# A second buffer for the matrix-memory heads' weights, and the next head's weights ahead of this head's norm

**Profiler page.** One profiled execution on the slowest core, in us unless ns is written; L12 is line 12 of the kernel. 1 busy time (PEld: TensorE's weight loads), 2 busy tenths in 40 slices (PEclk: granted clock), 3 DMA queues, 4 the chain that ended last, 5 costly groups with the idle time before them and its releaser, 6 DMA issues.

```text
span 1208.5 us, 22109 instructions
## 1 busy us (share of the span) xinstructions
PE 1175.1 (97%) x8462; PEld 1115.4 (92%) x8462; DVE 929.2 (77%) x1398; ACT 636.5 (53%) x1247; POOL 96.1 (8%) x128
## 2 busy tenths in 40 slices
PE   8999999999999999999989999999999999999997
PEld 7999999999999799999966779979999999999986
DVE  7998999899989834634347662278989999899986
ACT  6665655565556433132256543345665655565565
POOL 2000000000000003614035001100000000000000
PEclk9999999999999999999999999999999999999999
DMA  8225224324224422323310101222143233223232
GB/s 262 72 69 140 71 80 131 97 62 121 78 86 146 105 53 70 86 62 88 89 39 15 40 1 36 83 102 71 53 131 98 79 98 105 87 88 105 88 131 79
DMA packets 162821, 105.62 MB, mean 87 GB/s; under 512 B 16983, under 2 KB 160428, under 8 KB 162208
## 3 DMA queue, kind: packets, MB, share of 16 engines
q1 hardware_dynamic: 161344, 101.50, 28.9%
q0 software_dynamic: 1360, 2.74, 0.8%
q10 hardware_dynamic: 16, 0.00, 0.0%
HBM read 95.95 MB, written 8.28 MB: 86 GB/s over the span
## 4 chain that ended last, share of the span: by engine, by line
PE 86%; DVE 7%; issue 2%; ACT 2%; DMA 1%; POOL 0%; DVEq 0%; SPq 0%; ACTq 0%; POOLq 0%
PE PS L639 52%; PE PS L392 17%; PE PS L681 4%; PE PS L2315 2%; PE PS L2272 2%; PE PS L410 2%; PE PS L2301 1%; DMA RAWP<-in_ff_w_up 1%; PE PS L1975 1%; PE PS L424 1%; PE PS L1619 1%; ACT WQ_HI L740 1%; PE PS L437 1%; DVE SB L787 1%; DVE DW L2137 1%
## 5 line engine op out<-in xcount | busy, mean ns | idle before, releaser
L639 PE MATMUL PS<-HHI,WQ_HI 128*128 128x288 f32 x1120 | 331.4, 296 | 0.0
L639 PE MATMUL PS<-HLO,WQ_HI 128*128 128x288 f32 x1120 | 330.4, 295 | 0.0
L639 PE MATMUL PS<-HHI,WQ_LO 128*128 128x288 f32 x1120 | 329.4, 294 | 0.0
L740 ACT ACTIVATE WQ_HI<-SB 128x512 fp32r<-128x512 f32 (+2 forms) x288 | 163.9, 571 | 103.3 <-DVE SB L787 49.8
L639 PEld LDWEIGHTS PS<-HHI,WQ_LO 128*128 128x128 f32 x1120 | 210.9, 188 | 0.0
L639 PEld LDWEIGHTS PS<-HLO,WQ_HI 128*128 128x128 f32 x1120 | 210.2, 188 | 0.0
L639 PEld LDWEIGHTS PS<-HHI,WQ_HI 128*128 128x128 f32 x1120 | 209.9, 187 | 0.2 <-issue 0.2
L639 PE MATMUL PS<-UHI,WQ_HI 128*128 128x288 f32 x616 | 183.7, 298 | 7.5 <-DVE ULO L853 2.9
L639 PE MATMUL PS<-ULO,WQ_HI 128*128 128x288 f32 x616 | 181.5, 295 | 0.0
L639 PE MATMUL PS<-UHI,WQ_LO 128*128 128x288 f32 x616 | 181.3, 294 | 0.0
L740 ACT ACTIVATE WQ_HI<-RAWP 128x512 fp32r<-128x512 f32 (+2 forms) x216 | 121.7, 563 | 31.2 <-PE PS L639 23.4
(11 more groups left out here) (386 smaller groups left out, 2146.4 us busy)
## 6 DMA issues: line engine op xcount, KB each, us to landing
RAWP<-in_ff_w_gate SPq DMA_DIRECT2D x44, 512.0 KB, 4.0
RAWP<-in_ff_w_up SPq DMA_DIRECT2D x44, 512.0 KB, 5.3
RAWP<-in_ff_w_down SPq DMA_DIRECT2D x24, 768.0 KB, 4.4
RAW<-in_w_in SPq DMA_DIRECT2D x21, 512.0 KB, 3.8
x_spill<-X SPq DMA_DIRECT2D x2, 2304.0 KB, 8.3
XOLD<-x_spill SPq DMA_DIRECT2D x2, 2304.0 KB, 9.5
RAWP<-in_ff_w_down SPq DMA_DIRECT2D x8, 512.0 KB, 3.5
RAW<-in_w_out SPq DMA_DIRECT2D x8, 512.0 KB, 4.0
```

The source lines that it names most:

```text
L639: last = nc.tensor.matmul(PS[:, bank, 0:HT], w, h, start=i in (P1, P7, P2) and k == 0 and s == 0, stop=k == n - 1 and s == 2, skip_group_c ...
L740: nc.scalar.activation(wide(WQ_HI[:, i], n), src, ACT.Copy).then_inc(f["w_hi"].sem, 1)
```

**Timings so far.**

- median of three executions: 1210.55 us (1208.45 to 1211.15)
- the profiled execution, its time: 1210.54 us
- its span in the profile: 1208.5 us
- TensorE busy: 1175.1 us (97%)
- VectorE busy: 929.2 us (77%)
- ScalarE busy: 636.5 us (53%)
- GpSimd busy: 96.1 us (8%)
- granted TensorE clock, mean: 0.997

**Computes.**

```python
log_d = jnp.where(causal, b[..., :, None] - b[..., None, :] + ig[..., None, :], -jnp.inf)
m_t = jnp.maximum(log_carry, jnp.max(log_d, axis=-1))
d = jnp.exp(log_d - m_t[..., None])
s = jnp.einsum('bhtd,bshd->bhts', q, k) * d
num = jnp.einsum('bhts,bshd->bhtd', s, v) + w_carry[..., None] * jnp.einsum('bhvk,bthk->bhtv', C, q)
den = jnp.sum(s, axis=-1) + w_carry * jnp.einsum('bhk,bthk->bht', n, q)
den = jnp.maximum(jnp.abs(den), jnp.exp(-m_t))
h = jnp.moveaxis(num / den[..., None], 1, 2)
...
h_m = rms_norm(h_m.astype(x.dtype), m_head_g) * jax.nn.sigmoid(mo)
```

**Patch.** The odd heads get a tile of their own, `DW_ODD`, laid over the rows of `PJ2` that held the values. The wait of `args(h)` for the outputs of head h-1 becomes a wait for those of head h-2. ScalarE takes the exponentials of head h+1 before it copies the outputs of head h. VectorE makes weights(h+1) directly behind args(h+1), ahead of all of norm(h). The row of maxima of head 2 goes to `RB` and is loaded earlier. `MA_HI` and `MB_HI` change places in memory.

```diff
+        MA_HI = place("MA_HI", [P, MH, T], F32R, offset=u_at)
+        MB_HI = place("MB_HI", [P, MH, T], F32R, offset=u_at + 8 * ROW)
+        DW_ODD = place("DW_ODD", [P, 1344], offset=u_at + 8 * ROW)
...
-            return (RB[:], PAIR[:, 0], PJ2[:, 2], PJ2[:, 3])[h]
+            return (RB[:], PAIR[:, 0], RB[:], PJ2[:, 3])[h]
+
+        def dw_of(h):
+
+            return DW_ODD if h % 2 else DW
...
             for h in range(MH):
+                if h + 1 < MH:
+                    exponentials(h + 1)
                 act.wait_ge(m2["o_T"], h + 1)
...
                 nc.scalar.activation(HN[:], OS[:, :, 0:P], ACT.Square).then_inc(m2["sq"], 1)
-                if h + 1 < MH:
-                    exponentials(h + 1)
-                else:
+                if h + 1 == MH:
...
-                if h:
-                    dve.wait_ge(m2["o_T"], h)
-                    dve.wait_ge(m2["wgt"], 2 * h)
+                if h == 1:
+                    dve.wait_ge(m2["v_T"], TT)
+                elif h:
+                    dve.wait_ge(m2["o_T"], h - 1)
+                    dve.wait_ge(m2["wgt"], 2 * h - 2)
...
                 if h + 1 < MH:
                     args(h + 1)
+                    weights(h + 1)
                 else:
                     head_maxima(dve, 0)
...
                 nc.vector.tensor_tensor(S5[:, 2], S5[:, 2], S5[:, 1], ALU.mult).then_inc(m2["var"], 1)
-                if h + 1 < MH:
-                    weights(h + 1)
-                else:
+                if h + 1 == MH:
                     turned(dve, 0, True)
...
                 if h == 0:
+                    pool.wait_ge(m2["arg"], 2)
+                    pool.wait_ge(m2["we"], 1)
+                    maxima_in(2)
                     pool.wait_ge(m2["v_T"], TT)
-                    maxima_in(2)
                     maxima_in(3)
```

More of the change, by code:

```diff
@@ L283, in build @@
         assert at[0] <= h_at + 16 * ROW
-        MA_HI = place("MA_HI", [P, MH, T], F32R, offset=u_at + 8 * ROW)
+        MA_HI = place("MA_HI", [P, MH, T], F32R, offset=u_at)
         MA_LO = place("MA_LO", [P, MH, T], F32R, offset=u_at + 4 * ROW)
-        MB_HI = place("MB_HI", [P, MH, T], F32R, offset=u_at)
+        MB_HI = place("MB_HI", [P, MH, T], F32R, offset=u_at + 8 * ROW)
+        DW_ODD = place("DW_ODD", [P, 1344], offset=u_at + 8 * ROW)
+        assert 1344 * 4 <= 3 * ROW
         MB_LO = place("MB_LO", [P, MH, T], F32R, offset=u_at + 12 * ROW)
@@ L1974, in outputs @@
                     for i in range(j + 1):
-                        nc.tensor.matmul(dst, DW[:, DOFF[i] + (j - i) * P:DOFF[i] + (j - i + 1) * P], VT[:, i, h, :],
+                        nc.tensor.matmul(dst, dw_of(h)[:, DOFF[i] + (j - i) * P:DOFF[i] + (j - i + 1) * P], VT[:, i, h, :],
                                          start=i == 0, stop=i == j)
@@ L1979, in outputs @@
                 dst = PS[0:DEC, 6, VP:2 * VP]
-                nc.tensor.matmul(dst, DW[0:DEC, DOFF[4]:DOFF[4] + DEC], VT[0:DEC, 4, h, :], start=True, stop=False)
+                nc.tensor.matmul(dst, dw_of(h)[0:DEC, DOFF[4]:DOFF[4] + DEC], VT[0:DEC, 4, h, :], start=True, stop=False)
                 pe.wait_ge(m2["qw"], h + 1)
@@ L2051, in exponentials @@
             def exponentials(h):
+                dw = dw_of(h)
                 act.wait_ge(m2["arg"], 2 * h + 1)
-                nc.scalar.activation(DW[:, 0:SEQ], DW[:, 0:SEQ], ACT.Exp).then_inc(m2["dexp"], 1)
+                nc.scalar.activation(dw[:, 0:SEQ], dw[:, 0:SEQ], ACT.Exp).then_inc(m2["dexp"], 1)
                 act.wait_ge(m2["arg"], 2 * h + 2)
-                nc.scalar.activation(DW[:, SEQ:1280], DW[:, SEQ:1280], ACT.Exp)
-                nc.scalar.activation(DW[0:DEC, 1280:1344], DW[0:DEC, 1280:1344], ACT.Exp).then_inc(m2["dexp"], 1)
+                nc.scalar.activation(dw[:, SEQ:1280], dw[:, SEQ:1280], ACT.Exp)
+                nc.scalar.activation(dw[0:DEC, 1280:1344], dw[0:DEC, 1280:1344], ACT.Exp).then_inc(m2["dexp"], 1)
             nc.scalar.activation(WARM[:], EPSC[:], ACT.Exp)
@@ L2126, in args @@
             def args(h):
-                nb = nb_of(h)
+                nb, dw = nb_of(h), dw_of(h)
                 dve.wait_ge(m2["nb"], h + 1)
-                if h:
-                    dve.wait_ge(m2["o_T"], h)
-                    dve.wait_ge(m2["wgt"], 2 * h)
+                if h == 1:
[3 more added lines that the diff above has]
+                    dve.wait_ge(m2["wgt"], 2 * h - 2)
                 nc.vector.tensor_tensor(carried_q(h), PJ1[:, h, SEQ:T], carry(h), ALU.mult).then_inc(m2["qw"], 1)
@@ L2135, in args @@
                     end = SEQ if i < 4 else T
-                    last = nc.vector.tensor_scalar(DW[0:n, DOFF[i]:DOFF[i] + DLEN[i]], nb[0:n, c:end],
+                    last = nc.vector.tensor_scalar(dw[0:n, DOFF[i]:DOFF[i] + DLEN[i]], nb[0:n, c:end],
                                                    GC[0:n, i, h:h + 1], 0.0, ALU.add, ALU.min)
@@ L2142, in weights @@
             def weights(h):
+                dw = dw_of(h)
                 dve.wait_ge(m2["s_T"], h + 1)
                 dve.wait_ge(m2["tri"], 2 * h + 1)
-                nc.vector.tensor_tensor(DW[:, 0:SEQ], DW[:, 0:SEQ], PSF[:, 0:SEQ], ALU.mult).then_inc(m2["wgt"], 1)
+                nc.vector.tensor_tensor(dw[:, 0:SEQ], dw[:, 0:SEQ], PSF[:, 0:SEQ], ALU.mult).then_inc(m2["wgt"], 1)
                 dve.wait_ge(m2["tri"], 2 * h + 2)
-                nc.vector.tensor_tensor(DW[:, SEQ:1280], DW[:, SEQ:1280], PSF[:, SEQ:1280], ALU.mult)
-                nc.vector.tensor_tensor(DW[0:DEC, 1280:1344], DW[0:DEC, 1280:1344], PSF[0:DEC, 1280:1344],
+                nc.vector.tensor_tensor(dw[:, SEQ:1280], dw[:, SEQ:1280], PSF[:, SEQ:1280], ALU.mult)
+                nc.vector.tensor_tensor(dw[0:DEC, 1280:1344], dw[0:DEC, 1280:1344], PSF[0:DEC, 1280:1344],
                                         ALU.mult).then_inc(m2["wgt"], 1)
@@ L2216, in mix2_pool @@
                     n = FRAMES[i][1]
-                    blk = DW[0:n, DOFF[i]:DOFF[i] + n]
+                    blk = dw_of(h)[0:n, DOFF[i]:DOFF[i] + n]
                     last = nc.gpsimd.affine_select(out=blk, in_=blk, compare_op=ALU.is_ge, fill=0.0, base=0,
```

**Forecast.** A loop through VectorE was taken to bound the kernel between two heads. A first gate 0.65 us later and two rounds 1.3 us longer gave 3.3 us more: 1213.7 us predicted, between 1211.2 and 1215.6.

**Outcome.** Change in run time: +0.16%.

| | before | after |
|---|---|---|
| median of 18 executions | 1210.71 us (1208.45 to 1212.74) | 1212.92 us (1211.04 to 1214.72) |
| span of the profiled execution | 1208.5 us | 1210.1 us |
| outputs(0) to the first scores of the attention heads | 626.95 to 660.50: 33.55 us | 626.90 to 662.29: 35.39 us |
| round, from the gate of head 0 to that of head 1 | 638.94 to 649.38: 10.44 us | 639.03 to 650.32: 11.29 us |
| wait of TensorE ahead of outputs(2) | 1.18 us | 0.64 us |

The ratio of after to before is 1.0016, 95% interval 1.0010 to 1.0023: the change makes the kernel slower, by 2.2 us in the medians, by 1.9 us in the ratio, by 1.2 to 2.8 in its interval. (The ratios in this document are on record beside the medians and can differ from their quotient by 0.0002.) By the two traces the stage of the four heads grew by 35.39 - 33.55 = 1.84 us.

The account below looks back on a forecast made before the run.

Parts of the forecast that it names:

- What bounds the stage: Between two heads: a loop through VectorE bounds the kernel before, 10.44 us a round; TensorE idles only 1.18 us of it.
- Where TensorE would wait: Around the outputs: TensorE waits inside them for the normed head, rather than before them for the weights, 1.18 us before.
- The new round: Gate of one head to gate of the next: 11.75 us against 10.44, so 1.3 us more in each of two rounds.
- gate to the end of the arguments: First part of a round on VectorE, from the start of the gate until the arguments end: 3.53 us.
- to the end of the zeros: Next part of a round, from the end of the arguments to the end of the causal zeros: 2.05 us.
- the last weights: Part of a round behind the causal zeros, the last weights on VectorE: 1.06 us, read from the kernel before.
- the norm to the end of its root: Part of a round behind the weights, from the norm's start to the end of its root: 2.72 us.
- the rest of the norm: Behind the root: about 0.5 us of reciprocal and product, then 0.93 us for the norm's last step.
- turn back until the next gate: End of a round: the turn back on TensorE until the next gate starts, about 0.95 us.
- The first gate: Gate of head 0: comes at 639.6 us instead of 638.94, 0.65 us later, with its norm ending near 638.7.
- The sum: Whole loss over the heads: 0.65 + 2 x 1.3 = 3.3 us, which TensorE passes to the end.
- The other side: Arguments and norm overlap better, TensorE's idle 0.23 + 1.18 + 1.18 us go: 1208.0 us; faster had chance 0.09.

**Why the prediction was right, and which terms were too large.**

The measured outcome: 1212.92 us against 1210.71, ratio 1.0016 (1.0010 to 1.0023). The main cause is the order of work on VectorE and ScalarE. VectorE makes the weights of head h+1 ahead of the whole norm of head h, so it idles 1.35 us a round for exponentials and causal zeros, which the first half of the norm used to fill, and the norm then ends too late for TensorE, which waits for the normed head in the middle of its next outputs. Each of two rounds grew from 10.44 to 11.29 us. By the traces the order costs this much only together with a second cause: GpSimd's low part of the gated head stretches the arguments to 2.6 us. With that subtraction moved behind the causal zeros in both kernels the arguments take 1.4 us, and the rounds are 10.17 us in the old order and 10.21 in the new. With the order put back and the second buffer kept, the kernel took 1210.37 us against 1210.89 before (0.9995, 0.9986 to 1.0003) and the round was 10.37 us; with the new order and one buffer it took 1215.06 us (1.0033) and the rounds were 11.55 and 11.33 us.

Point by point:

- **What bounds the stage** was said to be a loop through VectorE: gate, arguments, exponentials, zeros, weights, norm, turn back, with TensorE idling in it. Right. With the arguments made 1.2 us shorter (1.42 us, not 2.62), the round of the changed kernel fell by 1.08 us, to 10.21; in a kernel bound by TensorE it would have stood. For the kernel before the loop was only just the bound: there the same move made the arguments 1.17 us shorter and the round 0.27, since VectorE then waited 0.77 us for ScalarE's square.
- **Where TensorE would wait** was said to be inside the outputs, for the normed head, rather than ahead of them, for the weights. Mostly right: it waits 1.17 us there in the rounds of heads 1 and 2. But 0.64 us of the old wait of 1.18 us ahead of the outputs stayed, where the prediction spoke of it as moved.
- **The new round** was put at 11.75 us (the terms as given add up to 11.74); it measured 11.29 us. The terms against the trace of the kernel after: gate to the end of the arguments 3.53 forecast, 3.49 measured; to the end of the zeros 2.05 and 2.06; the last weights 1.06 and 1.04; the norm to the end of its root 2.72 and 2.47; the rest of the norm 1.43 and 1.27; turn back until the next gate 0.95 and 0.96. So the step that was mis-sized is the norm: 4.15 us forecast, 3.74 measured. Its 2.72 us were read from a round in which ScalarE's table load for the root ended at 644.79 us, 0.23 us behind the last step before the root (644.56 us), and so was on the path. After the change the load ends at 646.41 us and that step at 647.75 us: the load is hidden, and the root starts 0.04 us behind the step. The norm's last step took 0.82 us, not 0.93. A time between two rows holds the waits of the old order, and these don't move with the work.
- **The first gate** was forecast 0.65 us later; it came 0.09 us later (639.03 against 638.94 us). Here too the norm was too long in the sum: it started at 634.35 us, 0.25 earlier than forecast, and ended at 638.08, 3.73 us, where 4.1 were taken.
- **The sum** was 3.3 us; by the trace the first gate and the two rounds give 0.09 + 0.85 + 0.84 = 1.78 us, by the medians it is 2.2 us. (1210.55 + 3.3 is 1213.85 us, not the 1213.7 that was stated.) From there on TensorE works without a pause, as was said, and the 1.78 us reach the end: the spans differ by 1.6 us. That the time of 1212.92 us lies only 0.8 us under the 1213.7 forecast owes something to luck. The stage grew by about half of what was forecast, and the starting point of the sum, 1210.55 us, was the median of three executions. Part of the 2.2 us goes with the granted clock: its mean was 0.9964 over the 18 executions after, against 0.9971 over 35 later ones of the kernel before. Among executions at 0.996 the medians differ by 1.3 us (1213.52 and 1212.22), among those at 0.997 by 0.9 us (1211.88 and 1211.00). Slower, the likeliest of the three outcomes at 0.64, is the direction that was measured, with the interval clear of 1; the prediction doesn't say how small a change it counts as the same.
- **The other side**, in which arguments and norm overlap better and TensorE's idle times go, needed the arguments without GpSimd's low part beside them. That was tried on its own: it brings the changed kernel to 1210.98 us, no faster than the kernel before in the same runs (1210.89), and the kernel before to 1209.72 us (0.9989, 0.9981 to 0.9998). It isn't what the change does, and even with it TensorE still waits 0.80 us for the normed head.

What stays open: with the order alone the median rose by 4.2 us (2.4 to 5.6) while its stage grew by 3.1 us in the trace; its mean granted clock was 0.9955 against 0.9971, and whether the order lowers it isn't shown. With the subtraction moved, new and old order differ by 1.3 us in the medians and by 0.2 us in the stage. Another place for the norm, with its first half between the arguments and the second part of the weights but the exponentials still early, wasn't tried.

**What to carry to other kernels.**

Double-buffering a tile frees a wait only if nothing else holds the work at the same place. Here the arguments stood behind the previous gate anyway, and in the old order the second buffer was worth 0.07 us a round; in the new order it was worth 1.28 us over the stage, 0.97 of them once, ahead of the first gate. Before work is pulled ahead on an in-order engine, ask what filled the latency of the engines that it waits for: a short chain that feeds a later step (here the norm, which TensorE needs in the middle of its next outputs) is worth more in that gap than behind it. Ask too what stretches the steps that the reordering puts in series: with the arguments at 2.6 us it cost 0.85 us a round, at 1.4 us 0.04. When a new loop is summed from old rows, take bare durations and count the waits between them anew.

**What the runs showed of the hardware that was not expected.**

One small VectorE instruction was held until a GpSimd instruction had ended. The last but one of the five arguments (tensor by scalar, 128x128 float32, both sides in SBUF) took 1427 ns beside GpSimd's subtraction of two 128x576 tiles (1578 ns), and 277 ns with the subtraction moved away. It began at 640.9 us and the next one at 642.2, when the subtraction (from 640.65 us) ended. With the subtraction moved, all five took 1.42 us together. The weights, a product of a tile in SBUF with one in PSUM, took 0.95 us beside the same subtraction and 0.95 us without it. The Trainium skill, page "SBUF — State Buffer", section "Who interferes with whom", says that the two engines share one pair of ports as an exclusive lock, that a tensor-by-scalar operation can take it in a 2-port mode, and that an operation of two tensors contends only with both inputs in SBUF; both numbers agree.

TensorE's granted clock fell for part of the stretch ahead of the four heads, but not at the same work in the two profiled executions. Before, it was 0.72 of full speed from 612 to 618 us, behind a pause of 1.06 us, and the scores of head 0 took 4.32 us; after, with the same pause, it was 1.00 there and those scores took 2.68 us, and it fell later, to 0.87 and 0.68. Each figure is the mean over its window; the clock itself has two levels, 1.2 and 2.4 GHz, and 1.00 is the upper one. The same scores differ by 1.64 us, nearly as much as the 1.84 us by which the stage grew. The windows before, then after (us, busy time of each engine, granted clock, DMA share, GB/s):

```profile
612.00:618.00 6.00, 5.57 (x16) 3.30 (x17) 3.07 (x8) 3.84 (x8) 2.75 (x6) 0.72 0.34 96
618.00:624.00 6.00, 3.62 (x30) 3.03 (x30) 3.34 (x6) 4.17 (x10) 1.25 (x5) 1.00 0.00 0
624.00:627.00 3.00, 2.11 (x18) 1.61 (x16) 1.60 (x3) 1.44 (x4) 2.26 (x4) 1.00 0.32 61
```

```profile
612.00:618.00 6.00, 5.20 (x27) 3.70 (x28) 3.44 (x8) 4.97 (x10) 3.09 (x6) 1.00 0.34 96
618.00:624.00 6.00, 3.62 (x25) 2.96 (x25) 3.66 (x6) 3.80 (x10) 1.91 (x7) 0.87 0.20 49
624.00:627.00 3.00, 2.33 (x12) 1.82 (x12) 1.58 (x4) 1.52 (x7) 2.97 (x6) 0.68 0.37 98
```

Within the stage of the heads, 627 to 662 us, the clock was 1.00 in both traces, so the comparison of their rounds is free of it.
